# One-hot rows of the first block's expert picks, made on GpSimd instead of VectorE

**Profiler page.** The page is one execution under the profiler, slowest core; times in us unless marked ns, Lnnn a source line. Parts: engine busy times, 40 slices in busy tenths (PEclk is TensorE's granted clock), DMA queues, the critical chain, the costliest instruction groups (busy, mean ns, idle before and its releaser), DMA issues.

```text
span 2489.4 us, 24202 instructions
## 1 busy us (share of the span) xinstructions
PE 2201.1 (88%) x8270; PEld 1357.7 (55%) x8270; DVE 1382.9 (56%) x3168; ACT 778.8 (31%) x2086; POOL 811.5 (33%) x743
## 2 busy tenths in 40 slices
PE   8999999999999999999988799998777877877776
PEld 6776787788888877766643243443333323333322
DVE  2324311357567344649997654434777657776544
ACT  3135431342011043752221232332333332333322
POOL 5211213130000023213667654553333433333332
PEclk9999999999999999899999999999998999999999
DMA  5996678357877668545899999999999999999997
GB/s 192 302 302 174 184 246 283 106 197 292 298 292 279 209 185 277 167 151 209 333 378 409 414 417 417 417 417 420 406 406 414 416 422 421 406 421 413 422 422 312
DMA packets 154552, 799.67 MB, mean 321 GB/s; under 512 B 15536, under 2 KB 16064, under 8 KB 98880
## 3 DMA queue, kind: packets, MB, share of 16 engines
q0 software_dynamic: 92160, 536.91, 53.0%
q1 hardware_dynamic: 62272, 261.22, 31.5%
HBM read 795.98 MB, written 136.31 MB: 374 GB/s over the span
## 4 chain that ended last, share of the span: by engine, by line
PE 50%; DMA 28%; DVE 11%; ACT 4%; POOL 4%; issue 3%; SPq 0%; DVEq 0%; POOLq 0%; ACTq 0%
DMA weights<-side_by_side,scratch 14%; PE bank L1607 12%; PE bank L1181 9%; PE bank L1183 9%; PE bank L1182 9%; DMA area<-in_peer_v,scratch 9%; DVE weights L2104 4%; PE bank L1293 3%; DMA area<-side_by_side,scratch 3%; PE bank L1228 2%; DMA weights<-in_w_in 1%; POOL weights L625 1%; POOL area L634 1%; PE bank L1353 1%; PE bank L1273 1%
## 5 line engine op out<-in xcount | busy, mean ns | idle before, releaser
L1607 PE MATMUL bank<-area,gain_row 128*128 128x512 f32 x1088 | 516.2, 613 | 130.9 <-ACT gain_row L1033 97.8
L2104 DVE CUSTOM_DVE_ANT_0 weights<-weights,bank 128x1024 f32<-128x1024 f32 x360 | 432.4, 1219 | 296.8 <-DMA weights<-side_by_side,scratch 267.2
L1607 PE MATMUL bank<-weights,gain_row 128*128 128x512 f32 x960 | 464.2, 628 | 94.5 <-ACT gain_row L1033 94.4
L1607 PEld LDWEIGHTS bank<-area,gain_row 128*128 128x128 f32 x1088 | 198.9, 193 | 431.9 <-issue 236.1
L1607 PEld LDWEIGHTS bank<-weights,gain_row 128*128 128x128 f32 x960 | 187.9, 201 | 361.0 <-issue 216.2
L652 POOL DMA_INDIRECT weights<-side_by_side,scratch x240 | 229.2, 955 | 340.7 <-PE bank L1607 328.9
L549 POOL CAST weights_split<-weights 128x2048 fp32r<-128x2048 f32 x25 | 47.3, 1894 | 821.1 <-DMA weights<-in_w_in 495.0
L2104 DVE CUSTOM_DVE_ANT_0 area<-area,bank 128x1024 f32<-128x1024 f32 x144 | 175.0, 1220 | 164.3 <-DMA area<-side_by_side,scratch 163.8
L1033 ACT ACTIVATE gain_row<-ident,scratch 128x128 f32<-128x128 f32 x512 | 188.1, 397 | 247.2 <-PE bank L1607 236.5
L652 POOL DMA_INDIRECT area<-side_by_side,scratch x144 | 142.6, 990 | 255.9 <-PE bank L1607 239.2
L1181 PE MATMUL bank<-h_T_high,weights_split 128*128 128x512 f32 (+1 forms) x544 | 212.1, 390 | 6.3 <-POOL weights_split L550 5.7
(11 more groups left out here) (315 smaller groups left out, 3217.4 us busy)
## 6 DMA issues: line engine op xcount, KB each, us to landing
side_by_side<-in_peer_u SPq DMA_DIRECT2D x64, 1024.0 KB, 12.0
side_by_side<-in_peer_v SPq DMA_DIRECT2D x64, 1024.0 KB, 15.8
weights<-in_w_ff SPq DMA_DIRECT2D x32, 1024.0 KB, 6.0
scratch<-in_w_ada SPq DMA_DIRECT2D x48, 512.0 KB, 6.9
weights<-in_w_in SPq DMA_DIRECT2D x22, 1024.0 KB, 10.3
area<-in_w_pq SPq DMA_DIRECT2D x4, 2048.0 KB, 9.4
weights<-in_w_mk SPq DMA_DIRECT2D x4, 1024.0 KB, 6.5
weights<-in_w_out SPq DMA_DIRECT2D x4, 1024.0 KB, 18.2
```

The costliest lines, as they stand in the source:

```text
L1607: ins = pe.matmul(acc[b][:, cols], wdiag[:, n % 4, :], row[:, cols], start=(r == 0), stop=(r == SLOTS - 1))
L2104: dve.tensor_tensor_reduce(out=row, in0=row, in1=token[b][:], scale=1.0, scalar=0.0, op0=ALU.mult, op1=ALU.add, accum_out=hid[:, r:r + 1]) ...
```

**Old kernel.**

- median of three runs: 2490.07 us (2488.62 to 2490.22)
- profiled execution: 2491.3 us, span 2489.4 us
- TensorE (PE) / VectorE (DVE) / ScalarE (ACT) / GpSimd (POOL) busy: 2201.1 / 1382.9 / 778.8 / 811.5 us
- dots of block 0 and later into `weights` (L2104): 360, 1219 ns each
- issues of `u` rows (L625) and `v` rows (L634) of block 0 into `weights`, `area`: 956 and 960 ns each
- DMA, busy tenths, slices 18 to 23 of 40 (from 1120 us): 4, 5, 8, 9, 9, 9, and 9 in nearly all that follow
- GB/s in the same slices: 151, 209, 333, 378, 409, 414

**Reference program.**

```python
def peer_ffn(h, wq, subkeys, u, v):
    q = (h @ wq).reshape(B, S, PEER_HEADS, 2, PEER_QDIM // 2)
    sub_scores = jnp.einsum('bshpk,hpnk->bshpn', q, subkeys)
    top_v, top_i = lax.top_k(sub_scores, PEER_TOPK)
    cand = (top_v[..., 0, :, None] + top_v[..., 1, None, :]).reshape(...)
    cand_i = (top_i[..., 0, :, None] * N_KEYS + top_i[..., 1, None, :]).reshape(...)
    best_v, best_pos = lax.top_k(cand, PEER_TOPK)
    expert = jnp.take_along_axis(cand_i, best_pos, axis=-1)
    gates = jax.nn.softmax(best_v, axis=-1)
    ...
    # per block of 128 tokens:
    ub = jnp.take(u, eb, axis=0)
    hid = jax.nn.gelu(jnp.einsum('tkd,td->tk', ub, xb), approximate=False) * gb
    vb = jnp.take(v, eb, axis=0)
    return jnp.einsum('tk,tkd->td', hid, vb)
```

**Change tried.** GpSimd gets a function that makes the one-hot rows of a quarter of block 0: it subtracts the pick's position from the candidate numbers, compares the difference with zero and multiplies by the candidates' expert numbers. It runs ahead of row 0 and at rows 8, 44 and 76 of GpSimd's issuing. VectorE signals when the positions are there and, in block 0, waits for the products and only sums them. The last step of the pick moves from row 0 to 5, 42 to 43 and 74 to 75. Blocks 1 to 3 are as before.

```diff
@@ -379,6 +379,7 @@
         gg_ready = sem("gg_ready")
         wq_landed = [sem(f"wq_landed{i}") for i in range(4)]
         sub_done, top_done, token_ready = map(sem, ("sub_done", "top_done", "token_ready"))
+        best_ready, onehot_ready = sem("best_ready"), sem("onehot_ready")
         gate_in, gate_exp, expert_ready, claimed = map(sem, ("gate_in", "gate_exp", "expert_ready", "claimed"))
         both_landed = [sem(f"both_landed{i}") for i in range(RING)]
         u_free = [sem(f"u_free{i}") for i in range(RING)]
@@ -611,6 +612,21 @@
             pool.iota(iota, [[1, CAND]], 0, 0, allow_small_or_imprecise_dtypes=True).then_inc(claimed, 1)
 
 
+            def onehots(q):
+
+                pool.wait_ge(best_ready, q + 1)
+                shape = [P, TOPK, CAND]
+                for i in range(2):
+                    ins = pool.tensor_tensor(onehot[i], iota[:, None, :].broadcast_to(shape),
+                                             bestf[:, i, :, None].broadcast_to(shape), ALU.subtract)
+                link(ins)
+                for i in range(2):
+                    ins = pool.tensor_scalar(onehot[i], onehot[i], 0.0, None, ALU.is_equal)
+                link(ins)
+                for i in range(2):
+                    ins = pool.tensor_tensor(onehot[i], onehot[i], cande[:, i, None, :].broadcast_to(shape), ALU.mult)
+                ins.then_inc(onehot_ready, 1)
+
             def up_row(r):
                 k, turn = r % RING, r // RING
                 if r % (SLOTS // QUARTERS) == 0:
@@ -651,7 +667,11 @@
                 index = bass.IndirectOffsetOnAxis(ap=expert[:, b % 2, r:r + 1], axis=0)
                 pool.indirect_dma_start(twin[k], None, side_by_side, index).then_inc(both_landed[k], 16)
 
+            pool.wait_ge(claimed, 1)
+            onehots(0)
             for r in range(SLOTS):
+                if r in (8, 44, 76):
+                    onehots((8, 44, 76).index(r) + 1)
                 if r in FIRST_DOWN:
                     down_row(FIRST_DOWN[r])
                 if r >= LAG + RING:
@@ -2073,18 +2093,24 @@
                     link(sums(cande, halves_i[:, 0], halves_i[:, 1]))
                     link(best_half(bestv[:, hs, :], bestp, lambda i: cand[:, i, :], candl, 2))
                     link(other_half(bestv[:, hs, :], bestp, candl, 2))
-                    link(dve.tensor_copy(bestf, bestp))
+                    if b == 0:
+                        dve.tensor_copy(bestf, bestp).then_inc(best_ready, 1)
+                    else:
+                        link(dve.tensor_copy(bestf, bestp))
                 else:
                     if b == 2:
                         dve.wait_ge(row_summed, place[0, (SLOTS // QUARTERS) * (q + 1) - 1] + 1)
                     shape = [P, TOPK, CAND]
-                    for i in range(2):
-                        ins = dve.tensor_tensor(onehot[i], iota[:, None, :].broadcast_to(shape),
-                                                bestf[:, i, :, None].broadcast_to(shape), ALU.is_equal)
-                    link(ins)
-                    for i in range(2):
-                        ins = dve.tensor_tensor(onehot[i], onehot[i], cande[:, i, None, :].broadcast_to(shape), ALU.mult)
-                    link(ins)
+                    if b == 0:
+                        dve.wait_ge(onehot_ready, q + 1)
+                    else:
+                        for i in range(2):
+                            ins = dve.tensor_tensor(onehot[i], iota[:, None, :].broadcast_to(shape),
+                                                    bestf[:, i, :, None].broadcast_to(shape), ALU.is_equal)
+                        link(ins)
+                        for i in range(2):
+                            ins = dve.tensor_tensor(onehot[i], onehot[i], cande[:, i, None, :].broadcast_to(shape), ALU.mult)
+                        link(ins)
                     for i in range(2):
                         ins = dve.tensor_reduce(eid[:, i, :], onehot[i], AX.X, ALU.add)
                     link(ins)
@@ -2140,16 +2166,18 @@
 
                 if b == 0:
                     if r == 0:
-                        for step in range(4):
+                        for step in range(3):
                             pick(0, 1, step)
+                    if r == 5:
+                        pick(0, 1, 3)
                     if r in (8, 12, 14):
                         add_mixed((8, 12, 14).index(r) + 1)
                     if r in (13, 16, 20):
                         reciprocal_root(N_PEER, (13, 16, 20).index(r) + 1)
-                    if r in (24, 30, 36, 42):
-                        pick(0, 2, (24, 30, 36, 42).index(r))
-                    if r in (56, 64, 68, 74):
-                        pick(0, 3, (56, 64, 68, 74).index(r))
+                    if r in (24, 30, 36, 43):
+                        pick(0, 2, (24, 30, 36, 43).index(r))
+                    if r in (56, 64, 68, 75):
+                        pick(0, 3, (56, 64, 68, 75).index(r))
                     if r in (60, 66, 84, 92):
                         normalise(0, (60, 66, 84, 92).index(r))
                     if r in (80, 82, 92, 94):
```

**Outcome.** The edit cost 0.95% of the run time.

The changed kernel took 2514.77 us (median of four runs, 2511.2 to 2521.79) against 2489.35 us (four runs; the table ahead has three): ratio 1.0095, interval 1.0074 to 1.0116. It is slower by 25 us. The prediction had the sign, but the time lies above its range (2490 to 2512). The profiled execution took 2512.34 us.

A forecast was written before the change was run, and what follows sets the result against it. The kernel was taken to live on the gather: GpSimd's row issues, and soon full DMA engines. 9 us minus 2, plus about 3 for refilling, made some 10 us later: 2500 us, range 2490 to 2512.

The forecast's parts named there:

- A hole in GpSimd's issuing is a later end: From the first picks on: little later room to catch up before the DMA engines are full, so delayed issuing delays the end.
- Quarter 0 hides behind TensorE: Quarter 0: the first four rows leave about 6 us later, hidden because row 4 waited 11.1 us for TensorE anyway.
- about 9 us late: Quarter 1: VectorE, held at row 5 until the one-hots are there, runs about 9 us late.
- some 4 had been forecast: Quarter 1: the 6.0 us wait ahead of row 16 takes part of the 10, so it leaves some 4 us late.
- 9.5 us, say 10: GpSimd's six operations per quarter, scaled to 864 elements: 1.98 us four times and 0.8 us twice; no rows issued meanwhile.
- near even: Quarters 2 and 3: VectorE loses some 2 us and gains 4.1, a gain of 1 us each at best.
- plus about 3 for refilling buffers: Term in the sum: about 3 us for refilling buffers, left emptier behind quarters 2 and 3.
- The rival, faster at 2483 us: GpSimd's operations run near VectorE's 1.06 us, 6 us a quarter fit its waits: about 2483 us; chance of faster 0.09.

**Why the prediction had the sign and missed the size.**

Rows are counted by their place in the first block; quarters 0 to 3 begin at rows 0, 32, 64 and 96.

**The main cause.** GpSimd issues the expert rows one by one, and while it makes one-hots no row leaves. It was held 11.8 us in each of four quarters. Of the time between rows 4 and 82 of the first block, 129.3 us before, the change made 152.2 us: 22.9 us, and from row 82 on both kernels need the same 1207 us. (The two profiled executions differ by 20.7 us and not by the 25 us of the medians, as the one after happened to reach this block 4.7 us earlier.) With GpSimd doing the same work for nobody, and VectorE making its own one-hots without a wait for GpSimd, the kernel was 1.26% slower (interval 0.91 to 1.60; three of its holds were 1.2 to 1.4 us longer): the hold alone is enough for the whole loss, and VectorE's standing is not needed for it.

**"A hole in GpSimd's issuing is a later end": right.** During the holds of quarters 2 and 3 the DMA engines moved 119 and 96 GB/s, against 280 around quarter 2's pick before, and nothing of it was caught up later: the time from row 82 to the end stayed within 1.1 us over six kernels.

**Quarter 0 hides behind TensorE, VectorE runs "about 9 us late" in quarter 1: right.** With quarters 0 and 1 alone on GpSimd, row 43 came 10.1 us later after row 4, and rows 43 to 82 took exactly their old time. Row 4 waits for TensorE in both kernels, which covers that row 0 leaves 7.8 us later, counted back from row 4. Row 16 left 6.4 us later where some 4 had been forecast. In quarter 1 the whole change also makes VectorE stand 9.79 us for the one-hots, and these runs do not part that from the missing rows. The run in which GpSimd worked for nobody shows that the hold alone makes as much: 10.8 us up to row 43, with a hold 1.2 us longer.

**"9.5 us, say 10" for a quarter on GpSimd: too small, by one operation.** The two-input operations came out near the estimate (1.64 and 1.85 us against 1.98). The comparison was scaled from a plain copy to 0.8 us and took 2.37. The hold is 11.8 us. The Trainium skill's GPSIMD Engine Reference, section 4.1, calls GpSimd about 2 times slower than VectorE at elementwise add, multiply and max with two inputs and roughly at line rate with one. For two inputs this case comes near it: 1.64 and 1.85 us against 1.06 are 1.5 and 1.7 times. Carried over to the comparison it does not hold, and the measurement decides: 2.37 us for 864 elements, 2.2 times the 1.06 us of VectorE's comparison.

**Quarters 2 and 3 "near even", "plus about 3 for refilling buffers": this step failed.** The sum gave them 1 us in all (minus 2, plus 3). Between rows 43 and 82 they cost 11.7 us with these two quarters alone on GpSimd (0.65% slower, interval 0.44 to 0.86), and 12.5 us in the whole change. The sum was made on VectorE, which was to stand some 2 us and be spared 4.1. On VectorE that came out nearly even (3.92 us stood, 4.1 spared), but it was the wrong engine to count on. GpSimd's own account from row 43 to 82 is: two holds of 11.8 us, 23.6 in all; waits before 3.92, 5.99, 1.35, 1.22 and 3.92 us, 16.4 in all; waits after 2.46, 1.73 and 1.00, 5.2 in all. Only 11.2 us of the 23.6 fell into former waits; 12.4 remain, and the trace shows 12.5. With holds of 9.5 us, as forecast, the same account would leave 7.8, an estimate: the dear comparison explains 4.6 us of the miss and the account on the wrong engine the larger rest.

On VectorE's side the term for refilling was the one too small. It waited for rows from the DMA 4.1 us after the hold of quarter 2 (four waits) and 5.7 us after that of quarter 3 (three, up to 3.46 us at one row), where it had waited for none at these rows before. After a hold a row leaves every 1.24 us and a dot can start every 1.14 us, so the buffers fill again only when VectorE turns to other work: GpSimd's next wait for a dot is at row 64. What VectorE was spared bought nothing: when it made its own one-hots again, with GpSimd held 1.4 us longer each time, rows 43 to 82 took only 3.1 us more.

**The loss of quarters 2 and 3 is not in proportion to the work.** With half of it on GpSimd its holds there lasted 6.1 us each, and both quarters together cost 1.2 us instead of 12.5. GpSimd's account holds again: of 12.1 us of holds 11.1 fell into former waits. So by these two runs some 5.6 us a quarter are covered here, and what a hold takes beyond that is lost. Between rows 4 and 43 it was otherwise: there only 2.2 us of the one hold of 11.8 fell into former waits (9.1 us of waits before, 6.9 after), and half the work still cost 5.1 us instead of 10.3.

**The rival, faster at 2483 us, did not come.** It asked for operations near VectorE's 1.06 us on GpSimd; they took 1.6 to 2.4. Its price does not come out either: 6 us a quarter were to fit into GpSimd's waits, and with half the work, holds of 6.1 to 6.8 us behind row 4, the kernel measured 0.21% slower (interval -0.05 to 0.47; VectorE was spared only half there).

What stays open: quarters 2 and 3 alone and quarters 0 and 1 alone were 0.65% and 0.67% slower, which is more than the 0.95% of the whole change, while their traces add up. The part changes were measured in other runs than the whole, beside a kernel before that took 2484 to 2508 us there, and the intervals only just allow both.

**What to carry to other kernels.**

Before giving an engine new work, ask what else leaves through its queue in order: here the arithmetic was small, but behind it stood the transfers on which the rest of the kernel runs. Count the hold against that engine's own waits which it can really fall into (here 11.2 us of 23.6 in two quarters, and 2.2 of 11.8 in another), not against the time that the relieved engine saves. Price each operation by a row of the same kind on that engine; a comparison is not a copy.

**What was not expected of the hardware.**

GpSimd's comparison with a constant (one input, 864 floats on 128 partitions) took 2.37 us, longer than its two-input multiplication (1.85 us) and subtraction (1.64 us) on the same shape.

With GpSimd working for nobody, its two products of 864 floats took 4.8 us beside VectorE's products of the same size and 3.8 us without them; VectorE's took 2.60 and 2.71 us instead of 1.05. In the changed kernel VectorE takes dots or stands beside GpSimd's work, and the dots started every 1.14 us as before.

The moment when TensorE releases row 4 differed by up to 10 us between the six profiled executions (1147.3 to 1157.3 us). GpSimd's `iota`, which stands ahead of everything that was changed, already starts between 1104.8 and 1114.5 us, and row 4 follows it by 41.2 to 42.8 us in all six: single traces are compared from there, not from the start.
